# Token pieces of two, two and four channel tiles, and a first unit that takes high parts first

### What does this kernel compute?

```python
D_MODEL = 1024; SEQ = 512
# ...
def rms_norm(x, gain):
    xf = x.astype(jnp.float32)
    y = xf * lax.rsqrt(jnp.mean(xf * xf, axis=-1, keepdims=True) + EPS)
    return (y * gain.astype(jnp.float32)).astype(x.dtype)
# ...
h = rms_norm(x, norm_mix[l])
proj = h @ w_in[l]                  # 1024 channels -> 6656 columns
q_a, k_a, v_a, q_b, k_b, v_b, u_c, g_logits = jnp.split(proj, IN_SPLITS, axis=-1)
# ... two attentions, pooling, gated merge, w_out, residual
h2 = rms_norm(x, norm_ffn[l])
x = x + conv_gated_mlp(h2, w_up[l], conv_w[l], conv_b[l], w_down[l])
```

### What was edited?

A token tile now comes in three pieces, of two, two and four channel tiles; the second pieces of all token tiles are loaded ahead of the weights of the second unit, the third ones behind them. Transposes and splits go by these pieces. Of the first unit each product takes its three matmuls in another order, with a wait for each part. The transposes of the second pieces stand among the first unit's products of token tiles two and three, those of the third pieces among the second unit's products of its first channel tile. The second unit goes by channel tile, then token tile, as before. Reused semaphores have their later counts raised by 16.

```diff
@@ -272,7 +272,17 @@
 
             return ps[:, X_BANKS[t], :].rearrange("p (k c) -> p k c", c=P)
 
+        XG = (slice(0, 2 * P), slice(2 * P, 4 * P), slice(4 * P, 8 * P))
+        XK = ((0, 2), (2, 4), (4, 8))
+
+        def x_group_landed(t, g):
+            return (x_landed[t][0], d_landed[t], x_landed[t][1])[g]
+
         def x_split(buf, t, g):
+            return buf[:, slice(*XK[g]), t * P:t * P + P]
+
+        def x_group_turned(t, g):
+            return x_turned(t)[:, 2 * (g % 2):2 * (g % 2) + 2, :] if g < 2 else x_turned(t)
 
 
             return buf[:, 4 * g:4 * g + 4, t * P:t * P + P]
@@ -333,8 +343,9 @@
         def _(sp):
             def x_load(t, g):
 
-                c = slice(g * WB, g * WB + WB)
-                sp.dma_start(x_in[:, t, c], xw[:, t, c]).then_inc(x_landed[t][g], 16)
+
+                c = XG[g]
+                sp.dma_start(x_in[:, t, c], xw[:, t, c]).then_inc(x_group_landed(t, g), 16)
 
             def load(n, slot, halves):
 
@@ -356,9 +367,11 @@
             sp.dma_start(w_raw[:, 0, 0:WB], win_v0[:, 0, :]).then_inc(first_landed, 16)
             for t in range(1, TT):
                 x_load(t, 0)
+            for t in range(TT):
+                x_load(t, 1)
             values(N_VA + 1, 1, V_A * P)
             for t in range(TT):
-                x_load(t, 1)
+                x_load(t, 2)
             values(N_VA + 2, 2, V_A * P)
 
             sp.wait_ge(rows_zero, 1)
@@ -633,8 +646,8 @@
 
             def xt_split_hi(t, g):
 
-                a.wait_ge(xt_rest_done if g else xt_done, t + 1)
-                act(x_split(xt_hi, t, g), x_turned(t), ACT.Copy).then_inc(xt_hi_ready, 1)
+                a.wait_ge(xt_rest_done if g == 2 else xt_done, TT * (g % 2) + t + 1)
+                act(x_split(xt_hi, t, g), x_group_turned(t, g), ACT.Copy).then_inc(xt_hi_ready, 1)
 
             def values_hi(n, u):
 
@@ -657,8 +670,8 @@
 
             def square(t):
 
-                for g in range(2):
-                    a.wait_ge(x_landed[t][g], 16)
+                for g in range(3):
+                    a.wait_ge(x_group_landed(t, g), 16)
                 if t:
                     a.wait_ge(ssq_done, t)
                 act(squares[:, :], x_in[:, t, :], ACT.Square, accum_out=tok[:, 0, t:t + 1]).then_inc(ssq_done, 1)
@@ -669,11 +682,13 @@
             first_hi(1).then_inc(hi_ready, 1)
             for t in range(1, TT):
                 xt_split_hi(t, 0)
+            for t in range(TT):
+                xt_split_hi(t, 1)
             values_hi(N_VA + 1, 1)
             square(0)
             square(1)
             for t in range(TT):
-                xt_split_hi(t, 1)
+                xt_split_hi(t, 2)
             values_hi(N_VA + 2, 2)
             square(2)
             square(3)
@@ -924,7 +939,7 @@
                 if m < 2 * NO:
                     a.wait_ge(osum_ready, s + 1)
                 elif u == 0:
-                    a.wait_ge(d_landed[s - NO], 32)
+                    a.wait_ge(d_landed[s - NO], 48)
                 if m < 4:
                     a.wait_ge(unit_done, N_OUT if m == 1 else N_OUT - 1)
                 else:
@@ -1044,7 +1059,7 @@
 
             def down_hi(m, e, u, use, wide=UNIT):
 
-                a.wait_ge(d_landed[2 * e + u], use * 32 + 64)
+                a.wait_ge(d_landed[2 * e + u], use * 32 + 80)
                 if isinstance(m, int) and m < 4:
                     a.wait_ge(unit_done, N_DOWN - 1 if m == 0 else N_DOWN)
                 else:
@@ -1126,7 +1141,7 @@
             def xt_split_lo(t, g):
 
                 d.wait_ge(xt_hi_ready, TT * g + t + 1)
-                v.tensor_tensor(x_split(xt_lo, t, g), x_turned(t), r32(x_split(xt_hi, t, g)), ALU.subtract)\
+                v.tensor_tensor(x_split(xt_lo, t, g), x_group_turned(t, g), r32(x_split(xt_hi, t, g)), ALU.subtract)\
                     .then_inc(xt_lo_ready, 1)
 
             def first_lo(i):
@@ -1158,11 +1173,13 @@
             first_lo(1).then_inc(lo_ready, 1)
             for t in range(1, TT):
                 xt_split_lo(t, 0)
+            for t in range(TT):
+                xt_split_lo(t, 1)
             values_lo(N_VA + 1, 1)
             for t in range(TT):
-                xt_split_lo(t, 1)
+                xt_split_lo(t, 2)
             values_lo(N_VA + 2, 2)
-            d.wait_ge(xt_lo_ready, 2 * TT)
+            d.wait_ge(xt_lo_ready, 3 * TT)
             parts_added(0)
             parts_added(2)
 
@@ -1860,14 +1877,14 @@
 
             def x_transposes(t, g):
 
-                pe.wait_ge(x_landed[t][g], 16)
-                if g == 1:
-                    pe.wait_ge(xt_lo_ready, t + 1)
+                pe.wait_ge(x_group_landed(t, g), 16)
+                if g:
+                    pe.wait_ge(xt_lo_ready, TT * (g - 1) + t + 1)
                 if (t, g) == (2, 0):
                     pe.wait_ge(gmix_ready, 1)
-                for k in range(4 * g, 4 * g + 4):
+                for k in range(*XK[g]):
                     last = nc.tensor.transpose(x_turned(t)[:, k % 4, :], x_in[:, t, k * P:k * P + P], ident[:, :])
-                last.then_inc(xt_rest_done if g else xt_done, 1)
+                last.then_inc(xt_rest_done if g == 2 else xt_done, 1)
 
             def value_product(bank, k, t, c, slot):
 
@@ -1885,22 +1902,44 @@
                             last.then_inc(v_b_half, 1)
                 last.then_inc(unit_done, 1)
 
+            def first_products(kk, t):
+
+
+                bank, tk, c = V_A_BANKS[t], slice(t * P, t * P + P), slice(kk * WB, kk * WB + WB)
+                pe.wait_ge(xt_hi_ready, t + 1)
+                if t == 0:
+                    pe.wait_ge(hi_ready if kk else first_hi_ready, 1)
+                mm3(ps[:, bank, :], xt_hi[:, kk, tk], w_hi[:, 0, c], start=kk == 0, stop=False)
+                pe.wait_ge(xt_lo_ready, t + 1)
+                mm3(ps[:, bank, :], xt_lo[:, kk, tk], w_hi[:, 0, c], start=False, stop=False)
+                if t == 0:
+                    pe.wait_ge(lo_ready if kk else first_lo_ready, 1)
+                return mm3(ps[:, bank, :], xt_hi[:, kk, tk], w_lo[:, 0, c], start=False, stop=False)
+
             x_transposes(0, 0)
             warm(1)
             x_transposes(1, 0)
-            for t in range(TT):
-                pe.wait_ge(xt_lo_ready, t + 1)
-                for kk in range(2):
-                    if t == 0:
-                        pe.wait_ge(lo_ready if kk else first_lo_ready, 1)
-                    last = value_product(V_A_BANKS[t], kk, t, slice(kk * WB, kk * WB + WB), 0)
-                    if t == 0:
-                        x_transposes(kk + 2, 0)
+            first_products(0, 0)
+            first_products(1, 0)
+            x_transposes(2, 0)
+            first_products(0, 1)
+            x_transposes(3, 0)
+            first_products(1, 1)
+            for t in (2, 3):
+                x_transposes(2 * t - 4, 1)
+                first_products(0, t)
+                x_transposes(2 * t - 3, 1)
+                last = first_products(1, t)
             last.then_inc(unit_done, 1)
-            for t in range(TT):
-                x_transposes(t, 1)
-            values(N_VA + 1, V_A_BANKS, 1)
-            pe.wait_ge(xt_lo_ready, 2 * TT)
+            pe.wait_ge(lo_ready, N_VA + 2)
+            for kk in range(2):
+                for t in range(TT):
+                    pe.wait_ge(xt_lo_ready, TT + t + 1)
+                    last = value_product(V_A_BANKS[t], 2 + kk, t, slice(kk * WB, kk * WB + WB), 1)
+                    if kk == 0:
+                        x_transposes(t, 2)
+            last.then_inc(unit_done, 1)
+            pe.wait_ge(xt_lo_ready, 3 * TT)
             values(N_VA + 2, V_A_BANKS, 2)
             pe.wait_ge(rows_landed, 11 * 16)
             for t in range(2):
```

### Where does the old version spend its time?

How to read it: one execution, slowest core, us unless ns; L and a number is a source line. 1 busy time by engine, 2 the same in 40 slices (tenths; PEclk the granted TensorE clock), 3 DMA queues, 4 the chain that set the end, 5 groups by cost and what they waited for, 6 DMA issues and landing times.

```text
span 815.6 us, 11483 instructions
## 1 busy us (share of the span) xinstructions
PE 809.4 (99%) x3840; PEld 671.1 (82%) x3840; DVE 638.0 (78%) x942; ACT 418.7 (51%) x587; POOL 24.0 (3%) x42
## 2 busy tenths in 40 slices
PE   8999999999999999999999999999999999999998
PEld 6888888888888888888878888888888888888886
DVE  5958888867668676577788968777777888898797
ACT  6547676656645544435346464433443344566653
POOL 1010010000000060000000000000000000000000
PEclk9999999999999999999999999999999999999999
DMA  6342333312222224265637322665565555577455
GB/s 212 104 130 78 91 91 88 92 53 78 77 77 75 68 78 140 81 212 184 181 131 233 99 77 84 205 206 196 190 203 192 185 176 194 164 222 208 148 183 173
DMA packets 131071, 115.37 MB, mean 141 GB/s; under 512 B 6260, under 2 KB 109656, under 8 KB 129888
## 3 DMA queue, kind: packets, MB, share of 16 engines
q1 hardware_dynamic: 130048, 112.47, 43.9%
q0 software_dynamic: 672, 2.12, 0.9%
q10 hardware_dynamic: 320, 0.40, 0.2%
HBM read 101.31 MB, written 13.65 MB: 141 GB/s over the span
## 4 chain that ended last, share of the span: by engine, by line
PE 97%; DVE 2%; issue 0%; ACT 0%; DVEq 0%; ACTq 0%
PE ps L1832 30%; PE ps L1833 29%; PE ps L1834 29%; PE ps L1964 2%; PE ps L1954 2%; PE ps L1979 1%; PE ps L1978 1%; PE ps L1869 1%; DVE w_lo L1115 0%; PE ps L2160 0%; PE ps L1853 0%; DVE out_sb L1817 0%; PE ps L1928 0%; PE ps L1947 0%; PE ps L1929 0%
## 5 line engine op out<-in xcount | busy, mean ns | idle before, releaser
L1832 PE MATMUL ps<-h_lo,w_hi 128*128 128x512 f32 x704 | 276.7, 393 | 0.0
L1833 PE MATMUL ps<-h_hi,w_hi 128*128 128x512 f32 x704 | 274.1, 389 | 0.0
L1834 PE MATMUL ps<-h_hi,w_lo 128*128 128x512 f32 x704 | 274.1, 389 | 0.0
L1115 DVE TENSOR_TENSOR w_lo<-w_raw,w_hi 128x1024 fp32r<-128x1024 f32 x104 | 128.1, 1232 | 68.1 <-ACT w_hi L626 33.9
L1832 PEld LDWEIGHTS ps<-h_lo,w_hi 128*128 128x128 f32 x704 | 132.2, 188 | 27.9 <-DVE h_lo L1632 0.3
L1834 PEld LDWEIGHTS ps<-h_hi,w_lo 128*128 128x128 f32 x704 | 132.1, 188 | 27.8
L1833 PEld LDWEIGHTS ps<-h_hi,w_hi 128*128 128x128 f32 x704 | 132.2, 188 | 26.2
L626 ACT ACTIVATE w_hi<-w_raw 128x1024 fp32r<-128x1024 f32 x72 | 76.3, 1059 | 139.6 <-PE ps L1834 139.5
L620 ACT ACTIVATE w_hi<-w_raw 128x1024 fp32r<-128x1024 f32 x32 | 33.9, 1059 | 62.7 <-PE ps L1834 59.5
L1680 DVE TENSOR_TENSOR conv_in<-ps,r_ffn 128x512 f32<-128x512 f32 x44 | 30.3, 689 | 22.5 <-PE ps L1834 22.2
L1034 ACT ACTIVATE conv_out<-conv_in,par 128x512 f32<-128x512 f32 x44 | 35.5, 806 | 9.6 <-DVE conv_in L1680 9.6
(11 more groups left out here) (287 smaller groups left out, 1360.7 us busy)
## 6 DMA issues: line engine op xcount, KB each, us to landing
w_raw<-in_w_in_dram SPq DMA_DIRECT2D x103, 256.0 KB, 3.2
w_raw<-in_w_up_dram SPq DMA_DIRECT2D x88, 256.0 KB, 3.2
raw_t<-in_w_down_dram SPq DMA_DIRECT2D x9, 1024.0 KB, 8.7
down_sums<-t_sum SPq DMA_DIRECT2D x9, 1024.0 KB, 5.8
w_raw<-in_w_down_dram SPq DMA_DIRECT2D x33, 256.0 KB, 3.1
w_raw<-down_sums SPq DMA_DIRECT2D x33, 256.0 KB, 3.8
raw_o<-in_w_out_dram SPq DMA_DIRECT2D x6, 512.0 KB, 4.9
w_raw<-down_sums SPq DMA_DIRECT2D x22, 128.0 KB, 2.9
```

Source lines behind the costliest of these rows:

```text
L1115: v.tensor_tensor(w_lo[:, slot, :], w_raw[:, slot, :], r32(w_hi[:, slot, :]), ALU.subtract)\
L1832: mm3(dst, l_hi, r_lo, start=start, stop=False, **kw)
L1833: mm3(dst, l_hi, r_hi, start=False, stop=False, **kw)
L1834: return mm3(dst, l_lo, r_hi, start=False, stop=stop, **kw)
```

### What were the times without the change?

| | |
|---|---|
| median of 3 runs | 817.46 us (817.46 to 818.35) |
| the profiled execution's own time | 817.51 us |
| its span in the trace | 815.6 us |
| TensorE busy, matmuls | 809.4 us (99%), 3840 matmuls |
| VectorE busy | 638.0 us (78%) |
| ScalarE busy | 418.7 us (51%) |
| chain that ended last | TensorE 97%, VectorE 2% |
| granted clock of TensorE | 1.00 |

### What was expected?

TensorE was taken to bound the whole kernel. VectorE's low parts 5.3 us late, against a slack of 0.7 us, made TensorE end 4.6 us late: 822.1 us, range 820.0 to 824.0.

### Faster or slower?

New time over old: 1.0065, so slower.

The changed kernel takes 822.84 us (median of 6 runs, 822.61 to 824.49) against 817.65 us for the kernel before in the same runs (817.28 to 819.85): ratio 1.0065, 95% interval [1.0055, 1.0075]. It is slower by about 5.2 us.

The account below looks back on a forecast made before the run.

Parts of the forecast that it names:

- TensorE would wait in front of the second unit: Before unit two: split, high and low parts against 0.7 us of matmuls; TensorE waits about 2.6 us, starting near 16.7 us.
- The split ahead of them: After the last second piece's transpose, before the second unit's weights: a split of some 0.4 us, an estimate.
- the third pieces' transposes would make the second unit longer: In the second unit: 16 third transposes add 1.9 us; it ends near 24.1 us against 21.2 us before.
- the third unit's weights would come late in the same way: Behind the last third-piece split: 3.4 us of chain against 2.7 us of matmuls, 0.7 us more.
- VectorE could not catch up before the first `h_lo`: After the third unit's low parts, 5.3 us late: VectorE, busy 5.93 of 6 us, stays late until the first `h_lo`.
- nothing later gives time back: After the first `h_lo`: TensorE ends 4.6 us late and nothing later gives that back.
- the first unit above all: At the start: first product about 0.9 us earlier, of which about 0.2 us is left at the unit's end near 14 us.
- that limit: In the first unit: the second weight half still limits the second product, despite an earlier first product.
- the slack ahead of the first `h_lo`: Before the change `h_lo` was ready at 37.7 us and TensorE came near 38.4 us: a slack of 0.7 us.
- earlier high parts would be worth little: At the start: no wait for low parts helps the first product start about 0.9 us earlier; about 0.2 us is left.

### Why was the prediction right?

The forecast was 822.1 us, slower by about 4.6 us; measured were 822.84 us, slower by 5.2 us. The main cause is the order of work on three engines in the first 25 us: the second unit's weights are split behind pieces that are transposed late, so TensorE waits 2.44 us, and the 16 transposes that could fill the wait are kept for the unit behind it. Splitting these weights earlier brought the kernel to 820.13 us, moving the transposes into the wait to 820.05 us, and both together to 818.83 us, 1.0007 [0.9998, 1.0017] of the kernel before. The two don't add up (2.7 us, 2.8 us, together 4.0 us), because both act on the same wait: the first removes all of it, the second fills all but 0.70 us of it.

Point by point:

- That TensorE would wait in front of the second unit for a split, 1.35 us of high parts and 1.42 us of low parts: right, 2.44 us against 2.6 us forecast. The split ahead of them, some 0.4 us in the forecast, took 0.38 us. ScalarE took up the weights at 14.22 us, though they had landed by 10.65 us in the kernel that splits them earlier. The Trainium skill, "TensorE: Matmul & The Clock Gate", section "Architectural detail: the array is 16× 32×32, not 1× 128×128", states that ScalarE and VectorE are strict FIFOs and never take a later instruction first; the trace agrees, with ScalarE idle for 0.53 or 0.54 us ahead of each of the last four small pieces, from 11.20 us on, and the weights taken up only behind them.
- That the third pieces' transposes would make the second unit longer by 1.9 us: right, and shown by taking them out of it: with the weights split earlier the unit takes 7.30 us with these transposes inside (14.55 us to 21.85 us, where the next matmul would follow) and 5.55 us with them in front of it (16.10 to 21.65 us), 1.75 us less.
- That the third unit's weights would come late in the same way: right, 0.70 us of waiting against 0.7 us.
- That VectorE could not catch up before the first `h_lo`, and nothing later gives time back: right. In the profiled execution the third unit's low parts and the first `h_lo` are both 7.28 us late, the tile on that `h_lo` starts 6.82 us late, and the span is 7.0 us longer. Of this 1.6 us is the lower clock (worked out from two rounds of 3.88 us, where the next two took 1.13 us each); the other 5.2 us are the measured difference.
- Two terms of the sum were mis-sized, the first unit above all. The forecast had it end 0.2 us earlier, near 14 us. Its last matmul starts at 14.21 us and the next in line would follow at 14.44 us, against 14.13 us before: 0.3 us later. The first product did start earlier, at 6.73 us instead of 7.39 us, but that counts for nothing, because the second product needs the second half of this unit's weights. The forecast had named that limit and still left 0.2 us. The low part of this half ends at 8.56 us instead of 8.70 us, 0.14 us earlier; ScalarE had waited 0.78 us for the half to land. Behind it now stand 19 matmuls and 12 transposes instead of 21 and 4, and from there to the end of the unit it takes 5.88 us instead of 5.43 us, 0.45 us more. In all five profiles with the smaller pieces the unit ends 5.88 to 5.91 us behind this low part, although the first product starts at five times from 6.29 to 6.73 us; in the other profile of the changed kernel the low part came 0.5 us sooner, and the unit ended 0.5 us sooner.
- The other term is the slack ahead of the first `h_lo`, 0.7 us in the forecast. A lateness of 7.28 us cost TensorE 6.82 us there, so it is 0.46 us. The second unit starts at 17.05 us, 0.35 us later than the forecast's 16.7 us; with 0.24 us of slack that is the 0.6 us between 4.6 and 5.2 us.

The low part of the second weight half and the matmul that waits for it, before and after the change:

```profile
7.95 0.75 DVE L1135 SCALAR_TENSOR_TENSOR w_lo<-w_raw,g_mix,w_hi 128x512 fp32r<-128x512 f32 x1 [0.71 <-ACT w_hi L656]
...
8.75 0.50 PE L1832 MATMUL ps<-w_lo,xt_hi 128*128 128x512 f32 x1
```

```profile
7.81 0.75 DVE L1150 SCALAR_TENSOR_TENSOR w_lo<-w_raw,g_mix,w_hi 128x512 fp32r<-128x512 f32 x1 [0.75 <-ACT w_hi L669]
...
8.61 0.50 PE L1917 MATMUL ps<-w_lo,xt_hi 128*128 128x512 f32 x1
```

That earlier high parts would be worth little fits this. The measurement of the new order alone, in the kernel before with pieces of four channel tiles, is too coarse to show it: 817.79 us, 0.9994 [0.9985, 1.0004].

What stays open is the last 0.76 us between the kernel with both orders put right and the kernel before. Its first `h_lo` is 1.77 us late, with the two squares of ScalarE at 14.22 us instead of 11.93 us ahead of the third pieces, but the difference in time is not resolved from none.

### What carries over to other kernels?

When a piece of work is cut finer, each engine that follows it in order gets a longer list, and what matters is where the list's other items stand: here the weights of the next unit stood behind the last and latest of the small pieces. Follow the last small piece through every engine to the next wait of the busiest one, and compare that chain with the work that this engine still has. Work that doesn't need what the engine waits for (here 1.91 us of transposes) belongs in front of the wait, not behind it.

### What did the runs show of the hardware?

TensorE's granted clock fell to 0.50, the 1.2 GHz level, after a single wait of 2.44 us, in both profiles of the changed kernel: at 18.0 us in one, 1.0 us after work had resumed, and at 17.0 us in the other, 0.5 us after. It was back at 1.00 by 21.5 and 20.5 us. The cost was 1.6 us, worked out from the rounds of 3.88 and 1.13 us; from the unit's first matmul to its fourth block of transposes the two profiles took nearly the same, 5.81 and 5.79 us. By their mean clock the fall came in three of ten executions (0.998 against 1.000), and in none of the 30 of the three kernels without that wait (0.999 or 1.000). After waits of 0.70 us the clock stayed at 1.00 in all profiles. The Trainium skill, "TensorE: Matmul & The Clock Gate", Part 1, states that the clock has two states, 4/8 and 8/8; the windows agree, with 0.50 and 1.00, and values between only where a window holds both.

At the start the granted clock doesn't tell the pace. The first product of the changed kernel, at 6.73 us, had its matmuls 0.57 and 0.43 us apart, the distances that were found at the lower clock (18.40, 18.97 and 19.40 us); the one before the change, at 7.39 us, had them 0.31 and 0.23 us apart. The granted clock reads 1.00 for both. The earlier start is not the reason: with the second unit's weights split earlier the first product came at 6.29 us and had them 0.32 and 0.23 us apart, and in the profile of the new order alone it came at 8.58 us and had them 0.57 and 0.43 us apart. What set the pace there was not tried.
